# Small projections taken by tokens, and a compression with one token position per matmul: a change to a fused two-block transformer kernel

## The chip, the cores and the metric

The kernel runs on one core of a Trainium2 chip. The metric is device time of one execution in microseconds, the median over runs. Before the change it is 1131.34 us (three runs, 1127.06 to 1133.03).

The engines are TensorE (PE; its weight loads are shown apart as PEld), VectorE (DVE), ScalarE (ACT), GpSimd (POOL) and SyncE (SP), which here only issues DMAs. They run side by side and wait for each other on semaphores.

## The reference, cut to what matters

The input is 256 tokens of 1024 numbers, all in float32. A first block runs a convolution layer, a feed-forward layer, sparse attention with compressed keys (here "the attention stage") and another feed-forward layer. A second block runs an mLSTM and a forgetting attention side by side, cross-attention to 256 memory rows, and a feed-forward layer. The change touches three small products:

```python
# first block: compression of keys and values, 15 windows of 32 tokens, 2 groups, 64 numbers a head
blk = raw[:, :, idx] + pos                       # (group, 15, 32, 64)
blk = blk.reshape(B, G, n_cmp, L_CMP * HEAD_DIM) # 15 x 2048
k_cmp = silu(blk @ w1) @ w2                      # w1: 2048 x 64; the same for v

# first block: 48 gates, the last columns of the projection
proj = rmsnorm(x, norm_g) @ w_in                 # 1024 x (1024 + 48)
gates = sigmoid(proj[..., 1024:])                # per token, branch and head

# second block: 4 + 4 gate columns of the mLSTM, 8 forget columns of the attention
z = h @ w_in
ml_qk, ml_v, ml_o, ml_i, ml_f, fx_q, fx_k, fx_v, fx_f = split(z, splits)
ig = ml_i + ml_b_i
lf = log_sigmoid(ml_f + ml_b_f)
flf = log_sigmoid(fx_f + fx_b_f)                 # then cumulative sums along the tokens
```

## The kernel before, in words

**Products in three parts.** Every large product is made of float32r matmuls in three terms (`mm3`, lines 1714 to 1716): high half times high half, low times high, high times low. Activations are kept as `xn_hi` and `xn_lo`, 128 features x 256 tokens for each of 8 feature tiles (KT = 8). A product "by features" (`features`, `feature_pair`) holds weight columns as the stationary side and streams the 256 tokens; a product "by tokens" (`tokens`, `by_token`) holds 128 tokens as the stationary side and streams the weight columns, once for each of the two token tiles.

**Weights come in chunks.** A list, `chunks`, in the order of use, feeds everything. SyncE loads chunk c into one of 4 raw buffers when the chunk 4 before it has been split (or, if it isn't split, when PE has used it). ScalarE then writes the high half into one of 3 split slots (`split`, line 637); it waits until PE has used the chunk that held the slot, which is 3 split chunks earlier. VectorE writes the low half (line 1037), and PE waits for that. Each engine takes its instructions strictly in the order written; `through(c)` in the code of ScalarE and VectorE marks the point up to which chunks are split.

**The attention stage (345 to 400 us).** PE makes the key/value products (three chunks), ends at 355 us, and multiplies the compression windows (`phi`, line 1961). The windows hold sums of a token and a position (VectorE, line 1277). Two neighbouring tokens of a window stand on the two halves of the 128 partitions, so that 16 matmuls of 128 contraction rows make one of the two products; its weights are used as they come, in full float32. Each such matmul shows as two records in the trace. Then VectorE and ScalarE write the second normalised input `xn` (`take`, `take_hi`), PE makes the 48 gates by features (24 matmuls of 48 stationary columns, 256 streamed), and the first of four chunks for the queries. Then ScalarE's copy of the gates, `gates_f`, is turned back to tokens by two transposes (line 2009), and a sigmoid follows (line 809).

**The projection stage of the second block (700 to 790 us).** PE makes `ml_qk`, `ml_v`, `ml_o`, `fx_q`, `fx_k`, `fx_v`, then "rows", the 16 gate columns, by features: its chunk has 72 columns so that the three groups end at partitions 64, 32 and 0 of `bank[7]`. Then PE turns the memory (`turn_memory`, line 1739), ScalarE and VectorE write `xn` from it, and PE makes the memory's keys from the chunks xkv_k 0 to 3. Meanwhile VectorE and ScalarE work out the logarithms and sums along the 256 tokens in `row` (8 partitions); PE turns the result after xkv_k 2 (line 2104) and begins the mLSTM.

**GpSimd** makes constants and, in `root`, the inverse norms of each stage.

## Time and profile before

| | us |
|---|---|
| median of the runs | 1131.34 (1127.06 to 1133.03) |
| the profiled execution | 1131.34 |
| its span, first to last instruction | 1129.6 |
| around the span | 1.7 |
| mean granted clock of TensorE | 0.979 of full speed |

| engine | busy us | share |
|---|---|---|
| PE | 1061.7 | 94% |
| PEld | 939.0 | 83% |
| DVE | 663.9 | 59% |
| ACT | 501.0 | 44% |
| POOL | 64.4 | 6% |

A row of the timeline gives the start, the duration, the engine, the line of the kernel, what is written from what, the shapes, the number of like instructions in a row and, in brackets, the idle time before it with what ended it. Durations of PE overlap: the pace of a stream of matmuls is read from the distance of their starts, not from the duration of one. A granted clock of 1.00 is 2.4 GHz, one of 0.50 is 1.2 GHz.

### The profile page before, as it was taken

The page shows a single profiled execution, that of the slowest core. Times are in us where ns is not written, and L with a number is a line of the kernel's source. Part 1 is how long each engine was busy: PE and PEld are TensorE (multiplying, and loading weights), DVE is VectorE, ACT ScalarE, POOL GpSimd, SP SyncE. Part 2 cuts the span into 40 slices and gives each one's busy share as a digit, 9 for nine tenths or more (in the row PEclk, how much of TensorE's full clock was granted, in tenths as well). Part 3 has the DMA queues.
Part 4 walks back from the last instruction along what each step waited for, and adds up shares of the span by engine and source line. Part 5 has one row for each costly group of instructions (what it writes and reads, how often), then busy time and mean ns, then how long its engine had stood idle before and what let it go on. Part 6 is the DMA issues. An engine that isn't in the chain of part 4 may idle for free.

```text
span 1129.6 us, 17098 instructions
## 1 busy us (share of the span) xinstructions
PE 1061.7 (94%) x7243; PEld 939.0 (83%) x7243; DVE 663.9 (59%) x1014; ACT 501.0 (44%) x708; POOL 64.4 (6%) x103
## 2 busy tenths in 40 slices
PE   6995999999999978999999999999998989999997
PEld 5873699999989845899999989988667978999996
DVE  4875456555557597655555568756454545555554
ACT  5322344444444466554443453545343445444442
POOL 3000075000000000000000001000000000000000
PEclk9997899999999989999999999999899999999999
DMA  8666247666644500756666646535134515655540
GB/s 231 183 205 155 75 118 221 185 187 187 186 119 143 194 1 1 243 148 201 199 173 186 201 128 221 178 119 180 38 112 133 167 35 187 193 182 193 180 149 38
DMA packets 189574, 174.28 MB, mean 154 GB/s; under 512 B 12822, under 2 KB 165270, under 8 KB 189498
## 3 DMA queue, kind: packets, MB, share of 16 engines
q1 hardware_dynamic: 187528, 169.87, 49.3%
q10 hardware_dynamic: 1874, 3.30, 0.8%
q8 instruction: 57, 0.93, 0.4%
q14 instruction: 19, 0.16, 0.0%
q0 software_dynamic: 96, 0.02, 0.0%
HBM read 171.24 MB, written 1.93 MB: 153 GB/s over the span
## 4 chain that ended last, share of the span: by engine, by line
PE 83%; DVE 10%; ACT 3%; DMA 2%; issue 2%; SPq 1%; POOLq 0%; POOL 0%; ACTq 0%; DVEq 0%
PE bank L1714 25%; PE bank L1715 24%; PE bank L1716 24%; DVE split_lo L1037 2%; PE bank L1892 2%; ACT split_hi L637 1%; DVE xn_lo L1054 1%; PE bank L1749 1%; DVE soft L1324 1%; DMA act<-u_rows 1%; DVE soft L1343 1%; DMA u_rows<-u 1%; ACT xn_hi L675 1%; PE bank L2169 1%; PE bank L2170 1%
## 5 line engine op out<-in xcount | busy, mean ns | idle before, releaser
L1037 DVE TENSOR_TENSOR split_lo<-raw,split_hi 128x2048 fp32r<-128x2048 f32 (+1 forms) x157 | 356.6, 2278 | 181.6 <-ACT split_hi L637 181.3
L1714 PE MATMUL bank<-xn_hi,split_hi 128*128 128x256 f32 x1456 | 416.2, 286 | 4.7 <-DVE xn_lo L1054 4.1
L1715 PE MATMUL bank<-xn_lo,split_hi 128*128 128x256 f32 x1456 | 412.5, 283 | 0.0
L1716 PE MATMUL bank<-xn_hi,split_lo 128*128 128x256 f32 x1456 | 412.4, 283 | 0.0
L637 ACT ACTIVATE split_hi<-raw 128x2048 fp32r<-128x2048 f32 (+1 forms) x157 | 296.6, 1893 | 127.4 <-PE bank L1716 123.7
L1714 PEld LDWEIGHTS bank<-xn_hi,split_hi 128*128 128x128 f32 x1456 | 278.4, 191 | 10.9 <-issue 4.8
L1715 PEld LDWEIGHTS bank<-xn_lo,split_hi 128*128 128x128 f32 x1456 | 278.6, 191 | 1.5
L1716 PEld LDWEIGHTS bank<-xn_hi,split_lo 128*128 128x128 f32 x1456 | 278.5, 191 | 0.0
L1714 PE MATMUL bank<-split_hi,ffa_hi 128*128 128x512 f32 x320 | 125.5, 392 | 1.8 <-DVE ffa_lo L1037 1.8
L1715 PE MATMUL bank<-split_lo,ffa_hi 128*128 128x512 f32 x320 | 125.0, 391 | 0.0
L1716 PE MATMUL bank<-split_hi,ffa_lo 128*128 128x512 f32 x320 | 124.7, 390 | 0.0
L1714 PE MATMUL bank<-split_hi,xn_hi 128*128 128x512 f32 (+1 forms) x208 | 84.3, 405 | 11.0 <-DVE split_lo L1037 6.0
L760 ACT ACTIVATE soft<-soft 128x256 f32<-128x256 f32 x44 | 18.4, 418 | 161.7 <-DVE soft L1250 161.7
L1715 PE MATMUL bank<-split_lo,xn_hi 128*128 128x512 f32 (+1 forms) x208 | 82.0, 394 | 0.0
L1716 PE MATMUL bank<-split_hi,xn_lo 128*128 128x512 f32 (+1 forms) x208 | 81.6, 392 | 0.0
L1714 PEld LDWEIGHTS bank<-split_hi,ffa_hi 128*128 128x128 f32 x320 | 60.3, 188 | 13.5 <-issue 2.1
L1716 PEld LDWEIGHTS bank<-split_hi,ffa_lo 128*128 128x128 f32 x320 | 60.2, 188 | 12.7
L1715 PEld LDWEIGHTS bank<-split_lo,ffa_hi 128*128 128x128 f32 x320 | 60.3, 188 | 11.1
L1714 PEld LDWEIGHTS bank<-split_hi,xn_hi 128*128 128x128 f32 x208 | 40.9, 197 | 23.6 <-DVE split_lo L1037 6.8
L568 POOL TENSOR_SCALAR msq<-ssq 128x1 f32<-128x1 f32 x20 | 6.4, 322 | 931.4 <-ACT scaled L645 931.2
L675 ACT ACTIVATE xn_hi<-bank,vecT 128x256 fp32r<-128x256 f32 x72 | 27.9, 479 | 64.3 <-PE bank L1749 41.6
L1054 DVE SCALAR_TENSOR_TENSOR xn_lo<-bank,vecT,xn_hi 128x256 fp32r<-128x256 f32 x72 | 29.6, 477 | 33.4 <-ACT xn_hi L675 33.3
(287 smaller groups left out, 944.5 us busy)
## 6 DMA issues: line engine op xcount, KB each, us to landing
raw<-in_ffn_w_in SPq DMA_DIRECT2D x88, 512.0 KB, 5.3
raw<-in_w_ff SPq DMA_DIRECT2D x32, 1024.0 KB, 5.4
raw<-in_ffn_w_out SPq DMA_DIRECT2D x22, 1024.0 KB, 4.8
raw<-in_w_in SPq DMA_DIRECT2D x14, 1024.0 KB, 5.4
raw<-in_a_pw_w SPq DMA_DIRECT2D x16, 512.0 KB, 7.0
raw<-in_w_xkv SPq DMA_DIRECT2D x8, 1024.0 KB, 5.6
raw<-in_a_pw_w SPq DMA_DIRECT2D x4, 1024.0 KB, 6.8
raw<-in_b_w_in SPq DMA_DIRECT2D x4, 1024.0 KB, 5.9
```

The costliest lines, as they stand in the source:

```text
L637: nc.scalar.activation(split_slot[m % SPLITS][0][:, 0:n], raw[c % RAWS][:, 0:n], ACT.Copy).then_inc(split_hi, 1)
L675: x = nc.scalar.activation(xn[0][:, kt, :], bank[n][:, S * (kt % 2):S * (kt % 2) + S], ACT.Copy, scale=vecT[:, g:g + 1])
L760: nc.scalar.activation(softf[:, b], softf[:, b], ACT.Silu).then_inc(gate_act, 1)
L1037: return nc.vector.tensor_tensor(dst, src, hi.bitcast(F32), ALU.subtract)
L1054: x = nc.vector.scalar_tensor_tensor(out=xn[1][:, kt, :], in0=bank[n][:, S * (kt % 2):S * (kt % 2) + S], scalar=vecT[:, g:g + 1], in1=xn[0 ...
L1324: x = nc.vector.tensor_tensor_reduce(out=scores_of(i)[:, piece], in0=src, in1=bias, scale=-DH ** -0.5, scalar=3e38, op0=ALU.add, op1=ALU.m ...
L1343: x = nc.vector.tensor_scalar(scores_of(i)[:, piece], scores_of(i)[:, piece], coef[:, i % 2, n:n + 1], None, ALU.mult)
L1714: mm(dst, left[0], right[0], start=start, stop=False)
L1715: mm(dst, left[0], right[1], start=False, stop=False)
L1716: return mm(dst, left[1], right[0], start=False, stop=stop)
L1749: x = nc.tensor.transpose(bank[kt // 2][:, S * (kt % 2) + P * t:S * (kt % 2) + P * t + P], h[:, t, P * kt:P * kt + P], ident[:, :])
L1892: x = mm(bank[4 + n % 4][QUAD * q:QUAD * q + QUAD, 0:S], quad_w[:, slot, q, j, :], quad_u[:, slot, q, 4 * j:4 * j + S], start=j == 0, stop ...
```

## The change

Three products are done in another way.

1. The compression windows hold one token per column group; the two halves of the partitions hold the two groups, and the other group's half is zero. So there are 32 matmuls for each product in place of 16, and its weights are loaded twice, once for each half. The tile is set to zero by GpSimd ahead of `root`; VectorE fills it by 8 instructions in place of 16. PE waits for all 8 before the first.
2. The 48 gates are made by tokens: 48 matmuls of 128 stationary columns, 48 streamed, straight into the layout that the sigmoid reads. The copy and the two transposes go. ScalarE's sigmoid stands after the compression's silu.
3. The 16 gate columns of the second block are made by tokens (48 matmuls, 16 streamed), scaled by VectorE into `gtok`, and turned by six transposes behind the memory's. The chunk has 128 columns in place of 576.

The split of chunks moves too: the gates' low half stands behind the second `xn_lo`, and those of xkv_k 1 and 2 ahead of the memory's `xn`; xkv_k 3's now stands inside the chain of `row`.

```diff
-        window = ptf[:, 0:2 * 16 * 2 * NCMP].rearrange("p (b m g n) -> p b m g n", b=2, m=16, g=GROUPS)
+        window = ptf[:, 0:2 * 32 * 2 * NCMP].rearrange("p (b l g n) -> p b l g n", b=2, l=32, g=GROUPS)
...
+            pool.wait_ge(h_ready, h_count(NSA, 0))
+            nc.gpsimd.memset(ptf[:, 0:2 * 32 * 2 * NCMP], 0.0).then_inc(window_zero, 1)
             for k in (NSA, FFN1, MEM, MID, IN2):
                 root(k)
...
-            sc.wait_ge(q_done, 1)
-            nc.scalar.activation(gates_f, bank[4][0:48, 0:S], ACT.Copy).then_inc(gates_copied, 1)
             through(chunk_of["q"][1])
...
+            sc.wait_ge(q_done, 1)
+            for t in range(TT):
+                x = nc.scalar.activation(gates[:, t, :], bank[4][:, 48 * t:48 * t + 48], ACT.Sigmoid,
+                                         scale=rstd[:, TT * NSA + t:TT * NSA + t + 1])
+            x.then_inc(gates_done, 1)
...
-            through(chunk_of["rows"][0] + 1)
+            through(chunk_of["rows"][0] + 3)
             take_hi(MEM)
-            through(chunk_of["rows"][0] + 3)
 
             sc.wait_ge(rows_done, 1)
             nc.scalar.activation(row[:, 2:4, :], row[:, 2:4, :], ACT.Exp).then_inc(act_link, 1)
+            through(chunk_of["xkv_k"][3])
...
             ve.wait_ge(kv_done, 1)
+            ve.wait_ge(window_zero, 1)
             copy_rows(NSA)
-            through(chunk_of["gates"][0])
...
-            through(chunk_of["rows"][0] + 1)
+            through(chunk_of["rows"][0] + 2)
+            ve.wait_ge(in2_done, 12)
+            for t in range(TT):
+                x = nc.vector.tensor_scalar(gtok[:, t, :], bank[6][:, 16 * t:16 * t + 16], rr[:, t:t + 1], None, ALU.mult)
+            x.then_inc(gates_copied, 1)
+            through(chunk_of["rows"][0] + 3)
             take(MEM)
-            ve.wait_ge(in2_done, 12)
-            for b, at in enumerate((64, 32)):
-                x = nc.vector.tensor_tensor(row[:, b, :], bank[7][at:at + FXH, 0:S], rows_r[at:at + FXH, :], ALU.mult)
-            link(x)
+            ve.wait_ge(in2_done, 13)
...
-            through(chunk_of["rows"][0] + 2)
-            through(chunk_of["rows"][0] + 3)
+            through(chunk_of["xkv_k"][3])
...
-                for m in range(16):
-                    x = mm(bank[7][0:DH, 2 * NCMP * b:2 * NCMP * b + 2 * NCMP], w[:, m, :],
-                           window[:, b, m, :, :].rearrange("p g n -> p (g n)"), start=m == 0, stop=m == 15)
+                for l in range(32):
+                    x = mm(bank[7][0:DH, 2 * NCMP * b:2 * NCMP * b + 2 * NCMP], w[:, l, :],
+                           window[:, b, l, :, :].rearrange("p g n -> p (g n)"), start=l == 0, stop=l == 31)
...
-            for kt in range(KT):
-                x = mm3(bank[4][0:48, 0:S], part(w, ALL, kt, slice(0, 48)), part(xn, ALL, kt, ALL),
-                        kt == 0, kt == KT - 1)
+            for t in range(TT):
+                x = tokens(bank[4][:, 48 * t:48 * t + 48], w, ALL, t)
...
-            for kt in range(KT):
-                x = mm3(bank[7][0:ROWS, 0:S], part(w, ALL, kt, slice(0, ROWS)), part(xn, ALL, kt, ALL),
-                        kt == 0, kt == KT - 1)
+            for t in range(TT):
+                x = tokens(bank[6][:, 16 * t:16 * t + 16], w, ALL, t)
             used(c, x)
             te.wait_ge(in2_scaled, 8)
             turn_memory()
 
+            te.wait_ge(gates_copied, 1)
+            for dst, c0 in ((bank[6][0:FXH, 0:S], 8), (bank[6][0:FXH, S:2 * S], 4), (bank[7][0:FXH, 0:S], 0)):
+                for t in range(TT):
+                    x = nc.tensor.transpose(dst[:, tok(t)], gtok[:, t, c0:c0 + 8], ident[:, :])
+            x.then_inc(in2_done, 1)
```

PE's order at the compression and the gates, before; `pt` is the tile with the windows, `raw` the unsplit weights, and shapes are stationary columns x streamed ones:

```order
L1714 MATMUL bank<-split_hi,xn_hi 128x256
L1715 MATMUL bank<-split_lo,xn_hi 128x256
L1716 MATMUL bank<-split_hi,xn_lo 128x256
L1961 MATMUL bank<-pt,raw 64x30 x32
L1714 MATMUL bank<-xn_hi,split_hi 48x256
L1715 MATMUL bank<-xn_lo,split_hi 48x256
```

and with the change:

```order
L1709 MATMUL bank<-split_hi,xn_hi 128x256
L1710 MATMUL bank<-split_lo,xn_hi 128x256
L1711 MATMUL bank<-split_hi,xn_lo 128x256
L1955 MATMUL bank<-pt,raw 64x30 x64
L1709 MATMUL bank<-split_hi,xn_hi 128x48
L1710 MATMUL bank<-split_lo,xn_hi 128x48
```

The 32 compression matmuls became 64, and the gates' stationary side went from 48 to 128 columns while the streamed side went from 256 to 48.

VectorE's order from the "rows" chunk to the chain of `row` in the second block, before (`scaled` is the memory of `row`, `act` the tile of values):

```order
L1037 TENSOR_TENSOR split_lo<-raw,split_hi 128x576
L1037 TENSOR_TENSOR split_lo<-raw,split_hi 128x2048
L1478 TENSOR_SCALAR act<-bank,rr 128x512 x2
L1054 SCALAR_TENSOR_TENSOR xn_lo<-bank,vecT,xn_hi 128x256 x8
L1485 TENSOR_TENSOR scaled<-bank,soft 8x256 x2
L1489 TENSOR_SCALAR scaled<-scaled,gate_bias 8x256 x2
L1491 SCALAR_TENSOR_TENSOR scaled<-scaled 8x512
L1037 TENSOR_TENSOR split_lo<-raw,split_hi 128x2048 x2
L1496 TENSOR_SCALAR scaled<-scaled 8x512
```

and with the change (`dist` is the memory of `gtok`):

```order
L1031 TENSOR_TENSOR split_lo<-raw,split_hi 128x128
L1031 TENSOR_TENSOR split_lo<-raw,split_hi 128x2048
L1470 TENSOR_SCALAR act<-bank,rr 128x512 x2
L1031 TENSOR_TENSOR split_lo<-raw,split_hi 128x2048
L1476 TENSOR_SCALAR dist<-bank,rr 128x16 x2
L1031 TENSOR_TENSOR split_lo<-raw,split_hi 128x2048
L1048 SCALAR_TENSOR_TENSOR xn_lo<-bank,vecT,xn_hi 128x256 x8
L1485 TENSOR_SCALAR scaled<-bank,gate_bias 8x256 x2
L1488 SCALAR_TENSOR_TENSOR scaled<-scaled 8x512
L1031 TENSOR_TENSOR split_lo<-raw,split_hi 128x2048
L1492 TENSOR_SCALAR scaled<-scaled 8x512
```

Two splits of 2048 columns moved from behind the memory's `xn_lo` to ahead of it; one of another chunk stands where they stood.

ScalarE's order at the same place, before:

```order
L637 ACTIVATE split_hi<-raw 128x576
L637 ACTIVATE split_hi<-raw 128x2048
L675 ACTIVATE xn_hi<-bank,vecT 128x256 x8
L637 ACTIVATE split_hi<-raw 128x2048 x2
L891 ACT_TABLE_LOAD
L891 ACTIVATE scaled<-scaled 8x512
```

and with the change:

```order
L635 ACTIVATE split_hi<-raw 128x128
L635 ACTIVATE split_hi<-raw 128x2048 x3
L673 ACTIVATE xn_hi<-bank,vecT 128x256 x8
L884 ACT_TABLE_LOAD
L884 ACTIVATE scaled<-scaled 8x512
L635 ACTIVATE split_hi<-raw 128x2048
```

The high halves of xkv_k 1 and 2 moved ahead of the memory's `xn_hi` as well.

## Rows read from the trace of the kernel before

**Rows 1.** The page, parts 1, 4 and 5: whole span.

```profile
PE 1061.7 (94%) x7243; PEld 939.0 (83%) x7243; DVE 663.9 (59%) x1014; ACT 501.0 (44%) x708; POOL 64.4 (6%) x103
...
PE 83%; DVE 10%; ACT 3%; DMA 2%; issue 2%; SPq 1%; POOLq 0%; POOL 0%; ACTq 0%; DVEq 0%
...
L637 ACT ACTIVATE split_hi<-raw 128x2048 fp32r<-128x2048 f32 (+1 forms) x157 | 296.6, 1893 | 127.4 <-PE bank L1716 123.7
L1714 PEld LDWEIGHTS bank<-xn_hi,split_hi 128*128 128x128 f32 x1456 | 278.4, 191 | 10.9 <-issue 4.8
```

**Rows 2.** Timeline from 345 to 361 us: start, duration, engine, line, shapes, count [idle].

```profile
351.20 5.24 DVE L1277 TENSOR_TENSOR pt<-v,posT 64x120 f32<-64x120 f32 x16
...
355.06 3.92 PE L1961 MATMUL bank<-pt,raw 128*64 128x30 f32 x64
...
356.48 3.23 DVE L1054 SCALAR_TENSOR_TENSOR xn_lo<-bank,vecT,xn_hi 128x256 fp32r<-128x256 f32 x8
```

**Rows 3.** Timeline of PE alone, 359.7 to 362.7 us.

```profile
359.76 0.32 PE L1714 MATMUL bank<-xn_hi,split_hi 128*48 128x256 f32 x1 [0.78 <-DVE xn_lo L1054]
...
362.61 0.28 PE L1714 MATMUL bank<-xn_hi,split_hi 128*128 128x256 f32 x1
```

**Rows 4.** Lines L1961 and L1986: durations ns min/median/max, first and last start.

```profile
L1961 PEld LDWEIGHTS bank<-pt,raw x64: 133/138/138, 355.1 to 358.7; 128*64 128x64 f32 x64
...
L1986 PEld LDWEIGHTS bank<-u,qT x32: 186/192/193, 383.1 to 393.4; 128*128 128x128 f32 x32
```

**Rows 5.** Timeline from 362 to 386 us.

```profile
368.45 0.32 PE L2009 MATMUL bank<-ident,gain_row 48*128 48x48 f32 x2
...
368.70 0.30 PE L2016 MATMUL bank<-hid,phi 64*64 64x30 f32 x4
...
383.14 1.97 PE L1986 MATMUL bank<-u,qT 128*128 128x32 f32 x16
```

**Rows 6.** Timeline of GpSimd near 149 us and ScalarE near 342 us.

```profile
148.97 0.74 POOL L606 MEMSET u<- 128x768 f32 x1
...
342.45 0.70 ACT L664 ACTIVATE root_diag<-ident,rstd 128x128 f32<-128x128 f32 x2
```

**Rows 7.** Timeline from 747 to 760.4 us.

```profile
747.51 0.28 PE L1714 MATMUL bank<-xn_hi,split_hi 128*72 128x256 f32 x1
...
747.71 1.41 DVE L1478 TENSOR_SCALAR act<-bank,rr 128x512 f32<-128x512 f32 x2 [1.15 <-PE bank L1716]
...
750.32 1.91 PE L1739 MATMUL bank<-ident,act 128*128 128x128 f32 x16
...
752.48 3.23 DVE L1054 SCALAR_TENSOR_TENSOR xn_lo<-bank,vecT,xn_hi 128x256 fp32r<-128x256 f32 x8 [3.37 <-ACT xn_hi L675]
...
753.50 0.35 PE L1714 MATMUL bank<-xn_hi,split_hi 128*128 128x256 f32 x1 [1.28 <-DVE xn_lo L1054]
...
757.87 4.47 DVE L1037 TENSOR_TENSOR split_lo<-raw,split_hi 128x2048 fp32r<-128x2048 f32 x2
...
760.20 0.39 PE L1714 MATMUL bank<-xn_hi,split_hi 128*128 128x256 f32 x1 [0.57 <-DVE split_lo L1037]
```

**Rows 8.** Timeline from 755 to 776 us, VectorE, then PE.

```profile
763.38 0.68 DVE L1499 SCALAR_TENSOR_TENSOR scaled<-scaled 8x512 f32<-8x512 f32 x1 [0.70 <-ACT scaled L893]
...
768.99 0.41 DVE L1516 SCALAR_TENSOR_TENSOR scaled<-scaled 8x256 f32<-8x256 f32 x1
...
771.89 0.41 PE L2104 MATMUL bank<-ident,scaled 8*128 8x8 f32 x4
```

**Rows 9.** Windows: length, busy us (count) of PE, PEld, DVE, ACT, POOL, granted clock, DMA.

```profile
355.00:362.00 7.00, 6.22 (x85) 6.05 (x84) 6.59 (x14) 4.82 (x9) 0.00 (x0) 1.00 0.54 169
395.20:398.60 3.40, 0.79 (x6) 0.55 (x6) 3.26 (x16) 2.35 (x9) 0.00 (x0) 1.00 0.00 0
398.60:405.40 6.80, 5.79 (x21) 3.79 (x22) 5.01 (x27) 2.70 (x11) 0.00 (x0) 0.50 0.00 0
794.70:801.30 6.60, 6.60 (x17) 4.37 (x18) 2.36 (x14) 3.46 (x14) 0.00 (x0) 0.50 0.31 119
```

More of the change, by code:

```diff
@@ L382, in build_kernel @@
         pair("kv", a["w_kv"], 3 * P, 5 * P, (kv_done, 3))
-        def phi_chunk(b, name):
-            chunk("phi", [(lambda s, q=q: s[DH * q:DH * q + DH, 0:16 * DH].rearrange("p (m e) -> p m e", e=DH),
-                           a[name].rearrange("(m q d) e -> q d m e", q=2, d=DH)[q]) for q in range(2)],
+        for b, name in enumerate(("phi_k_w1", "phi_v_w1")):
+            chunk("phi", [(lambda s, g=g: s[DH * g:DH * g + DH, :].rearrange("p (l e) -> p l e", e=DH),
+                           a[name].rearrange("(l d) e -> d l e", d=DH)) for g in range(2)],
                   (phi_done, b + 1), to_split=False)
-        phi_chunk(0, "phi_k_w1")
-        phi_chunk(1, "phi_v_w1")
         wide("gates", a["b_w_in"][0], D, 48, (q_done, 1))
@@ L405, in build_kernel @@
         half_rows("fx_v", w_in2, 3080, (in2_done, 11))
-        chunk("rows", [(lambda s, n=n, m=m: kn(s, ROWS)[:, :, 32 * n:32 * n + m], by_rows(w_in2)[:, :, c0:c0 + m])
-                       for n, (c0, m) in enumerate(((2048, 32), (2052, 32), (3592, 8)))], (in2_done, 12), cols=KT * ROWS)
+        chunk("rows", [(lambda s: kn(s, 16)[:, :, 0:8], by_rows(w_in2)[:, :, 2048:2056]),
+                       (lambda s: kn(s, 16)[:, :, 8:16], by_rows(w_in2)[:, :, 3592:3600])], (in2_done, 12), cols=KT * 16)
         for c in range(4):
@@ L804, in _ @@
             x.then_inc(kv_act, 1)
-            for b in range(4):
-                if b == 1:
-                    sc.wait_ge(gates_turned, 1)
-                    for t in range(TT):
-                        x = nc.scalar.activation(gates[:, t, :], bank[4][:, S + 48 * t:S + 48 * t + 48], ACT.Sigmoid,
-                                                 scale=rstd[:, TT * NSA + t:TT * NSA + t + 1])
-                    x.then_inc(gates_done, 1)
+            sc.wait_ge(q_done, 1)
[3 more added lines that the diff above has]
+            x.then_inc(gates_done, 1)
+            for b in range(4):
                 through(min(chunk_of["q"][b] + 2, chunk_of["q"][3] + 1))
@@ L1263, in _ @@
             ve.wait_ge(kv_done, 1)
+            ve.wait_ge(window_zero, 1)
             copy_rows(NSA)
-            through(chunk_of["gates"][0])
             for b in range(2):
@@ L1269, in _ @@
             for b in range(2):
-                for q in range(2):
+                kv = kvs[:, b, :].rearrange("p (n l) -> p l n", l=16)
+                for part in range(2):
+                    ls = slice(16 * part, 16 * part + 16)
                     for g in range(GROUPS):
                         half = slice(DH * g, DH * g + DH)
-                        kv = kvs[half, b, :].rearrange("p (n m q) -> p q m n", q=2, m=8)[:, q]
-                        pos_q = posT[half, b, :].rearrange("p (m q) -> p q m", q=2)[:, q]
-                        for part in range(2):
-                            ms = slice(8 * part, 8 * part + 8)
-                            nc.vector.tensor_tensor(window[DH * q:DH * q + DH, b, ms, g, :], kv[:, :, part:part + NCMP],
-                                                    pos_q[:, ms].unsqueeze(2).broadcast_to([DH, 8, NCMP]),
-                                                    ALU.add).then_inc(window_ready, 1)
+                        nc.vector.tensor_tensor(window[half, b, ls, g, :], kv[half, :, part:part + NCMP],
+                                                posT[half, b, ls].unsqueeze(2).broadcast_to([DH, 16, NCMP]),
+                                                ALU.add).then_inc(window_ready, 1)
             ve.wait_ge(kv_done, 3)
@@ L1509, in _ @@
             nc.vector.tensor_scalar(row[:, 0, :], row[:, 4, :], -float(DH) ** 0.5, None, ALU.mult)
[L1510 to L1512 removed]
+            link(nc.vector.scalar_tensor_tensor(out=row[:, 1, :], in0=bank[7][0:FXH, 0:S], scalar=gate_bias[:, 2:3],
                                                 in1=row[:, 5, :], op0=ALU.add, op1=ALU.subtract))
@@ L2006, in _ @@
                 if b == 0:
-                    te.wait_ge(gates_copied, 1)
-                    for t in range(TT):
-                        x = nc.tensor.transpose(bank[4][:, S + 48 * t:S + 48 * t + 48], gates_f[:, tok(t)],
-                                                ident[0:48, 0:48])
-                    x.then_inc(gates_turned, 1)
                     te.wait_ge(kv_act, 1)
```

18 lines of the change are left out of this document (7 added, 11 removed).

## The prediction

> **What bounds the kernel now.** I read the page's shares first, then the chain of waits, then the timelines of the two places that the change touches. PE is busy 94% of the span and carries 83% of the chain that ended last; VectorE has 10% of it, ScalarE 3%, DMA 2% [rows 1]. So what PE takes longer, or waits longer, before the queries of the attention stage or before the mLSTM moves all that follows: the next stage starts from PE's result, and nothing shown later waits for a clock of its own. At the compression PE's matmuls start at 355.06 us, right behind the last key/value product, and 0.78 us pass before the first gate matmul at 359.76, waiting for `xn_lo` [rows 2, 3]. In the second block PE goes from the gate columns (747.51) to the memory's transposes (750.32), waits 1.28 us for the memory's first `xn_lo`, starts xkv_k 0 at 753.50, and waits 0.57 us for the split of xkv_k 1 at 760.20 [rows 7].
>
> **What sets the pace of a small matmul.** The gates' 24 matmuls of 48 stationary columns take 359.76 to 362.61, 2.85 us, 0.119 each [rows 3]; the 24 of 72 columns 747.51 to 750.32, 2.81 us, 0.117 each [rows 7]. Both stream 256 columns. With the change, 48 matmuls load 128 stationary columns and stream 48 or 16. No row has that form in float32r. The nearest by loaded and streamed columns is line 1986, 128 loaded and 32 streamed in float32: 16 in 1.97 us, less the last one's 0.28 tail, over 15 distances, 0.113 us [rows 5]. With 64 loaded columns the pace is 3.7 us over 64 records, 0.058 [rows 4]. Half the loaded columns, half the pace: the load sets it, not the 30 columns streamed. The loads themselves last 192 ns in float32 and 191 in float32r for 128 columns [rows 1, 4], so I take 0.113 for float32r too. Low bound 0.058 (a load as quick as one of 64 columns), high bound 0.119 (the pace of the present gates).
> The Trainium skill, TensorE: Matmul & The Clock Gate, under LDWEIGHTS, puts a load at its columns over 1.2, which is 107 ns for 128; by it each set of 48 would be 0.3 us shorter than mine.
>
> **Compression.** 32 more matmuls, two records each, 64 x 0.058 = 3.7 us more on PE. Does it start as early? VectorE's windows take 16 instructions in 5.24 us, 0.328 each for 120 elements [rows 2]. Eight instructions of 240 elements: if 0.2 us of each is fixed and the rest grows, 0.455 x 8 = 3.6 us; at worst twice the present one, 0.655 x 8 = 5.2 us. They started at 351.20 [rows 2] and now start some 0.5 us earlier, since the gates' split no longer stands ahead; so they end at 354.3, or 355.9 at worst; PE is free at 355.06. Cost nil, at worst 0.9 us. Setting the tile to zero: GpSimd took 0.74 us for 768 columns [rows 6], 1920 are 1.9 us, from about 334; the norm it delays is used at 342.45 [rows 6] and the tile near 350. Hidden with 6 us to spare. The doubled load of the weights is issued before 331 us and used at 355; hidden too, as is the wait of the first query reload for PE, since one query chunk stands ready. **+3.7.**
>
> **Wait for `xn_lo`.** PE now ends the compression at 362.5, and `xn_lo` ends at 359.71 even if VectorE starts no earlier [rows 2]. The wait goes: **-0.78.** What is late next is the gates' split, behind `xn_lo`: 384 columns, done near 360. No new wait.
>
> **Gates.** 48 x 0.113 = 5.42 against 2.85: **+2.57.** The two transposes go, 368.45 to 368.70 [rows 5]: **-0.25.** ScalarE's copy goes and the sigmoid comes earlier than PE's need of the bank; nothing on the path. Attention stage: 3.7 - 0.78 + 2.57 - 0.25 = **+5.2 us**.
>
> **Gate columns of the second block.** 48 x 0.113 = 5.42 against 2.81: PE leaves them at 752.9 in place of 750.3, and the 16 transposes (1.91) end near 754.9. The six new ones (8 loaded columns; four like them took 0.41 [rows 8], so 0.3 to 0.8 us) fall into the wait for `xn_lo`.
> Now the moved splits. ScalarE's split of xkv_k 2 needs the slot that the gate columns' chunk frees, three chunks back, and it now stands ahead of `xn_hi`. PE frees it at 752.9; with 0.2 us of handover (747.51 to 747.71 [rows 7]) and 1.9 us [rows 1], the high half is done at 755.0. VectorE's low half, 4.47 / 2 = 2.24 us [rows 7], stands ahead of `xn_lo`: 757.25. Before, PE started 1.02 us after the first `xn_lo` began (752.48 to 753.50 [rows 7]); now at 758.3, not 753.5: **+4.8.** The wait of 0.57 before xkv_k 1 goes, since its split is long done: **-0.57.** VectorE and ScalarE, not PE, end last here.
> Is the chain of `row` late next? VectorE finishes `xn_lo` at 760.5, the first `row` steps at about 762. The split of xkv_k 3, now inside the chain, needs the slot of xkv_k 0, which PE leaves near 764.4; high half 766.5, low half 768.8, then the step before the logarithm and the logarithm itself, to 769.9. The rest took 763.38 to 769.40 [rows 8] and loses one instruction of 0.45: 775.4. PE arrives at 771.89 + 4.2 = 776.1. Slack 0.7 us, where it was 2.5; hidden, just. **+4.2 us.**
>
> **Sum.** 5.2 + 4.2 = 9.4 us. The profiled execution took 1131.34, of which 1129.6 are the span; it equals the median. Forecast 1140.7 us. With the low pace (0.058) the sets of 48 last 2.8 us: the attention stage costs 2.6, the second block 1.6 (the splits still stand ahead of `xn`), 1135.5. With the high pace and the late windows 0.6 + 0.9 + lost slack come on top: 1142.5. Two executions of one kernel differ by up to 0.5% here, so 5.7 us is what can be told from no change.
>
> **Rivals.**
> *A. The clock falls.* At 398.6 the granted clock fell to 0.50 after 3.4 us in which PE was busy for 0.79, and it was there for 6.8 us; near 795 for 6.6 us [rows 9]. If PE has work all through such a stretch, a fall costs half of it, 3.4 us; with PE waiting for part of it, say 1.7. For: the new sets stream 48 or 16 columns in 0.113 us, where the matmuls now stream 256, and the gate columns are followed by transposes and a wait of 3 us. Against: the compression already streams 30 columns in 0.058 us for 3.9 us, and the clock stayed at 1.00 from 355 to 362 [rows 9]; the weight loads keep PE occupied. One fall: 1142.4 to 1144.1; in both places, up to 1147.5.
> *B. Weight loads are no bound for float32r.* Then the pace is 0.058 and the time 1135.5, inside the band of no change. For: no row has the form. Against: equal durations of the loads [rows 1, 4].
> The Trainium skill has the rule for it (same page, Weight-path perf modes): a faster load is on when 128 weights are loaded and the type isn't FP32. If float32r counts as another type, it is rival B; the 191 ns against 192 speak for its being FP32 here.
> *C. The stretches of half clock are met differently.* They lie where PE idles, and all later work shifts by some microseconds against them. The two in the rows sum to 13.4 us [rows 9]; met by waits in place of work they would give back half, 6.7 us. The mean granted clock of 0.979 bounds all of them together: 0.021 x 1129.6 = 24 us of work lost. The kernel is faster from the point where more than 9.4 us come back, which takes both of these and more: 11 us back would be 1129.7. For: runs of this kernel differ by 6 us. Against: the idle time that calls them forth, 2.6 of 3.4 us in the attention [rows 9], isn't touched.
> *D. Part is absorbed.* If the split of xkv_k 2 hides (its slot were free early), the second block costs 2.6 + 0.5 = 3.1 less the 0.57, 2.5: 1139.1. If also a later stage waits for its loads, near 1136. Against: DMA has 2% of the chain [rows 1].
>
> **Chances.** Forecast (1138.5 to 1142.5) 0.50; A 0.24; B 0.10; D 0.07; C 0.03, and C together with B's pace (below 1125.7) 0.03; 0.03 for what I don't see. The 80% range reaches from B's time to one or two falls: 1135.5 to 1146.5. Slower by over 0.5%, that is above 1137.0: forecast, A, half of D and some of the rest, 0.80. Within: B, half of D, C alone, 0.17. Faster: 0.03, C with B.
>
> **What would show it.** Line 1955 with 128 records over 7.4 us; no wait before the gates; 48 matmuls of 128x48 over 5.4 us and of 128x16 over 5.4. In the second block `xn_lo` starts about 4.4 us after the last gate-column matmul, with the two splits of 2048 columns ahead of it, and PE waits some 3 us behind its transposes. PE's transposes of `row` shouldn't wait for VectorE. I am wrong if the pace of the small matmuls is below 0.1 us, if the granted clock is 0.50 behind either set, or if PE waits for `row`.

## The result and the profile after

The changed kernel is slower: 1149.36 us median (1148.55 to 1154.74, 4 runs) against 1132.18 us (1127.06 to 1134.72, 4 runs) of the kernel before, a ratio of 1.0156 with a 95% interval of 1.0119 to 1.0194. The direction was forecast, the size was not: the forecast was 1140.7 us with a range to 1146.5. All 18 executions of the changed kernel on record lie between 1144.4 and 1155.1 us. The profiled one took 1147.3 us, 2 less than the median; its span is 1145.5 against 1129.6, so 16.0 us have to be found.

The page of the changed kernel, parts 1, 4 and 5, answers to [rows 1]:

```profile
span 1145.5 us, 17318 instructions
...
PE 1079.9 (94%) x7359; PEld 956.3 (83%) x7359; DVE 662.2 (58%) x1005; ACT 500.5 (44%) x707; POOL 66.3 (6%) x104
...
PE 85%; DVE 8%; ACT 3%; DMA 2%; issue 1%; SPq 1%; POOLq 0%; POOL 0%; ACTq 0%; DVEq 0%
...
L1709 PEld LDWEIGHTS bank<-xn_hi,split_hi 128*128 128x128 f32 x1440 | 276.9, 192 | 9.1 <-issue 3.1
```

PE is busy for 18.2 us more, and its part of the chain rises from 83 to 85%: the time went into PE's work, not into waits. The mean duration of a weight load did not move (192 ns against 191), so it isn't the ordinary loads either. The timeline of the attention stage of the changed kernel answers to [rows 2, 3, 5] (start, duration, engine, line, shapes, count, and in brackets the idle time before it and who ended it):

```profile
349.95 4.77 DVE L1269 TENSOR_TENSOR pt<-v,posT 64x240 f32<-64x240 f32 x8
...
354.77 7.65 PE L1955 MATMUL bank<-pt,raw 128*64 128x30 f32 x128 [0.46 <-DVE pt L1269]
355.29 3.23 DVE L1048 SCALAR_TENSOR_TENSOR xn_lo<-bank,vecT,xn_hi 128x256 fp32r<-128x256 f32 x8 [0.57 <-ACT xn_hi L673]
...
362.35 0.29 PE L1709 MATMUL bank<-split_hi,xn_hi 128*128 128x48 f32 x1
362.49 0.27 PE L1710 MATMUL bank<-split_lo,xn_hi 128*128 128x48 f32 x1
...
364.72 0.35 PE L1709 MATMUL bank<-split_hi,xn_hi 128*128 128x48 f32 x1
364.89 0.39 PE L1710 MATMUL bank<-split_lo,xn_hi 128*128 128x48 f32 x1
...
370.44 0.56 PE L1709 MATMUL bank<-xn_hi,split_hi 128*128 128x256 f32 x1
...
392.83 0.63 PE L1977 MATMUL bank<-u,qT 128*128 128x32 f32 x4
```

The compression is there with its 128 records from 354.77 to 362.42. There is no wait ahead of the gates: the row at 362.35 has no bracket. But the 48 gate matmuls last until 370.44, 8.1 us, where 5.4 were forecast; from 364.7 on the same instruction takes 0.39 us in place of 0.27. The windows of the changed kernel show why (length, busy time and count of PE, weight loads, VectorE, ScalarE and GpSimd, granted clock, DMA share and GB/s):

```profile
354.80:362.40 7.60, 7.60 (x129) 7.56 (x129) 6.47 (x11) 4.79 (x10) 0.00 (x0) 1.00 0.33 99
362.40:364.70 2.30, 2.30 (x22) 2.30 (x22) 2.18 (x4) 0.69 (x1) 0.00 (x0) 1.00 0.78 208
364.80:370.40 5.60, 5.60 (x28) 5.60 (x28) 3.17 (x3) 2.90 (x7) 0.00 (x0) 0.50 1.09 365
370.40:375.00 4.60, 4.60 (x22) 4.60 (x23) 2.03 (x1) 2.29 (x3) 0.00 (x0) 0.50 1.05 385
...
757.40:760.70 3.30, 3.30 (x32) 3.30 (x30) 2.51 (x3) 1.91 (x1) 0.00 (x0) 1.00 0.96 295
760.70:764.50 3.80, 3.80 (x20) 3.80 (x20) 1.19 (x1) 0.00 (x0) 0.00 (x0) 0.50 0.39 111
764.50:767.50 3.00, 3.00 (x15) 3.00 (x16) 1.23 (x3) 2.51 (x3) 0.00 (x0) 0.50 0.60 233
```

The granted clock drops to 0.50 (1.2 of 2.4 GHz) 2.4 us into the gate matmuls, and stays there from 364.8 to 375.0. The last 27 gate matmuls stand in it, and behind them half of the first query chunk, which streams 256 columns and would otherwise run at full speed. The same happens 3.3 us into the gate columns of the second block, from 760.7 to 767.5. Read the two busy columns beside it: PE and its weight loads are busy for the whole of the 2.30 and 3.30 us ahead of both falls. Neither column announces the fall. The falls that the kernel before has look different: ahead of the one at 398.6 us PE was busy for 0.79 of 3.40 us [rows 9].

The second block of the changed kernel, which answers to [rows 7, 8]:

```profile
757.40 0.17 PE L1709 MATMUL bank<-split_hi,xn_hi 128*128 128x16 f32 x1
...
764.46 3.45 PE L1734 MATMUL bank<-ident,act 128*128 128x128 f32 x16
...
764.71 1.91 ACT L635 ACTIVATE split_hi<-raw 128x2048 fp32r<-128x2048 f32 x1 [5.14 <-PE bank L1711]
766.65 2.29 DVE L1031 TENSOR_TENSOR split_lo<-raw,split_hi 128x2048 fp32r<-128x2048 f32 x1 [1.62 <-ACT split_hi L635]
...
768.86 2.44 DVE L1048 SCALAR_TENSOR_TENSOR xn_lo<-bank,vecT,xn_hi 128x256 fp32r<-128x256 f32 x6
...
769.88 0.36 PE L1709 MATMUL bank<-xn_hi,split_hi 128*128 128x256 f32 x1 [1.31 <-DVE xn_lo L1048]
...
786.42 0.41 DVE L1511 SCALAR_TENSOR_TENSOR scaled<-scaled 8x256 f32<-8x256 f32 x1
...
787.43 0.41 PE L2094 MATMUL bank<-ident,scaled 8*128 8x8 f32 x4
```

To place the 16.0 us I take four marks of PE that all kernels have: the first compression matmul, the first compressed score (line 1986 before, at 383.14 [rows 5]), the first matmul of the second block's gate columns (747.51 [rows 7]), and the row transposes (771.89 [rows 8]). From the first mark to the second the changed kernel takes 392.83 - 354.77 = 38.06 us, before 28.08: +9.98. From the second to the third 364.57 against 364.37: +0.20. From the third to the fourth 787.43 - 757.40 = 30.03 against 24.38: +5.65. From there to the end +0.4, and up to the first mark -0.3. Sum 16.0 before rounding. The wait of 0.46 us for the windows, which the kernel before doesn't have, lies ahead of the first mark, and the start of the program varies by more than that. Otherwise the loss is in the two places that the change touches.

### The profile page after: what moved, and what is told of

It is laid out like the page before. It is cut to its first block, busy times and chain, and to the rows that moved or that the text cites. A ratio compares the mean times of both kernels' runs of the same rounds, so it can differ in the third digit from the quotient of the medians.

```text
span 1145.5 us, 17318 instructions
## 1 busy us (share of the span) xinstructions
PE 1079.9 (94%) x7359; PEld 956.3 (83%) x7359; DVE 662.2 (58%) x1005; ACT 500.5 (44%) x707; POOL 66.3 (6%) x104
## 4 chain that ended last, share of the span: by engine, by line
PE 85%; DVE 8%; ACT 3%; DMA 2%; issue 1%; SPq 1%; POOLq 0%; POOL 0%; ACTq 0%; DVEq 0%
PE bank L1709 25%; PE bank L1710 24%; PE bank L1711 24%; DVE split_lo L1031 2%; PE bank L1887 2%; ACT split_hi L635 1%; PE bank L1744 1%; DVE soft L1316 1%; DMA act<-u_rows 1%; DVE xn_lo L1048 1%; PE bank L1955 1%; PE bank L2159 1%; PE bank L2160 1%; DVE soft L1335 1%; PE bank L1724 1%
## 5 line engine op out<-in xcount | busy, mean ns | idle before, releaser
L1709 PE MATMUL bank<-xn_hi,split_hi 128*128 128x256 f32 x1440 | 411.9, 286 | 3.2 <-DVE xn_lo L1048 3.2
L1710 PE MATMUL bank<-xn_lo,split_hi 128*128 128x256 f32 x1440 | 408.2, 284 | 0.0
L1711 PE MATMUL bank<-xn_hi,split_lo 128*128 128x256 f32 x1440 | 408.2, 283 | 0.0
L1709 PE MATMUL bank<-split_hi,xn_hi 128*128 128x512 f32 (+3 forms) x240 | 94.6, 394 | 11.0 <-DVE split_lo L1031 6.0
L1710 PE MATMUL bank<-split_lo,xn_hi 128*128 128x512 f32 (+3 forms) x240 | 92.2, 384 | 0.0
L1711 PE MATMUL bank<-split_hi,xn_lo 128*128 128x512 f32 (+3 forms) x240 | 92.1, 384 | 0.0
L1709 PEld LDWEIGHTS bank<-split_hi,xn_hi 128*128 128x128 f32 x240 | 49.0, 204 | 23.9 <-DVE split_lo L1031 6.8
L1711 PEld LDWEIGHTS bank<-split_hi,xn_lo 128*128 128x128 f32 x240 | 49.1, 204 | 8.5
L1710 PEld LDWEIGHTS bank<-split_lo,xn_hi 128*128 128x128 f32 x240 | 49.3, 205 | 7.4
```

The source lines that it names most:

```text
L1709: mm(dst, left[0], right[0], start=start, stop=False)
L1710: mm(dst, left[0], right[1], start=False, stop=False)
L1711: return mm(dst, left[1], right[0], start=False, stop=stop)
```

## The experiments

Theory 1: the sum for instructions and waits was right, and what is missing are the two falls of the clock, brought about because the new sets stream few columns. Theory 2: the falls (or the loss) belong to something else: the doubled compression, the weight loads, the moved splits, or the place in the program. The four marks serve as a common yardstick below, since a ratio carries the whole kernel's spread: ten runs of one kernel differed by up to 1.4%.

**Compression alone.** The kernel before with this part of the change:

```diff
-                for m in range(16):
-                    x = mm(bank[7][0:DH, 2 * NCMP * b:2 * NCMP * b + 2 * NCMP], w[:, m, :],
-                           window[:, b, m, :, :].rearrange("p g n -> p (g n)"), start=m == 0, stop=m == 15)
+                for l in range(32):
+                    x = mm(bank[7][0:DH, 2 * NCMP * b:2 * NCMP * b + 2 * NCMP], w[:, l, :],
+                           window[:, b, l, :, :].rearrange("p g n -> p (g n)"), start=l == 0, stop=l == 31)
```

> The kernel before with the first part of the change alone: the compression with 32 positions per matmul pair instead of 16 (64 more narrow matmuls); gates and row chain stay as they were. Theory 1 (the clock falls behind the two sets of 48 matmuls that now stream 48 and 16 columns instead of 256, because those sets are fed by weight loads and the array streams few columns): nothing of the fall is in this kernel, the clock stays at 1.00 from 345 to 395 us, and the time is that of before +3.7 (matmuls) -0.8 (the wait for xn_lo) +0.5 (eight windows of 0.598 us) = +3.4 us, ratio 1.003. Theory 2 (it is the doubled compression, 7.7 us of narrow matmuls in a row, that brings the clock down, and the gates only stand in the fallen stretch): a stretch of 0.50 begins near 364 us here too, it now meets gate matmuls of 256 columns, and the time is before +3.4 +5 = +8.5 us or more.

Measured: 1137.97 us (10 runs), ratio 1.0053 (1.0018 to 1.0089). The windows of this kernel's profiled execution, the compression and what follows it:

```profile
351.80:359.40 7.60, 7.60 (x129) 7.56 (x129) 6.80 (x11) 3.96 (x7) 0.00 (x0) 1.00 0.33 100
359.40:369.40 10.00, 10.00 (x87) 9.77 (x86) 5.89 (x7) 4.59 (x8) 0.00 (x0) 1.00 1.02 337
```

No fall. From the first mark to the second it takes 382.70 - 351.80 = 30.90 us, +2.82. That is 3.73 more of matmuls less the wait of 0.78, and 0.13 less where one set runs into the next: the forecast's +3.7 - 0.78 within 0.1. Ahead of the first mark stands a wait for the windows that the kernel before doesn't have:

```profile
351.80 7.65 PE L1959 MATMUL bank<-pt,raw 128*64 128x30 f32 x128 [0.90 <-DVE pt L1276]
```

So this part of the change costs about 3.7 us in all, a ratio of 1.0033. The measured ratio came out above that, with the 1.0033 inside its interval, and with runs from 1129.9 to 1145.4. The profiled one was the shortest; so this trace could not exclude that in longer executions the compression does bring a fall. A second one was taken:

> The compression-only kernel once more, for the trace of another execution: the ten times before lay between 1129.9 and 1145.4 us with mean clocks of 0.982 down to 0.967, and the one that was profiled was the shortest, with no stretch of 0.50 behind the doubled compression. If in longer executions the doubled compression (7.7 us of matmuls that stream 30 columns) itself brings the clock down, a trace of one shows a stretch of 0.50 that begins between 355 and 366 us and the part from the compression to the query chunks is 5 us or more longer than in the short one. If the spread comes from elsewhere, the trace of a longer one shows that part as before (30.9 us from the first compression matmul to the first compressed score), and the extra stretches of 0.50 lie elsewhere. Median 1137 us, ratio 1.005 +- 0.003.

Measured: 1136.99 us (10 runs), ratio 1.0038 (1.0009 to 1.0067), and this time the profiled execution was a long one, 1142.03 us. Its timeline and two of its windows:

```profile
356.52 0.65 PE L1959 MATMUL bank<-pt,raw 128*64 128x30 f32 x8 [0.92 <-DVE pt L1276]
...
387.42 0.74 PE L1981 MATMUL bank<-u,qT 128*128 128x32 f32 x5
...
356.50:364.10 7.60, 7.58 (x129) 7.54 (x129) 6.80 (x11) 3.96 (x7) 0.00 (x0) 1.00 0.34 100
364.10:374.00 9.90, 9.90 (x87) 9.68 (x86) 5.76 (x7) 4.60 (x8) 0.00 (x0) 1.00 1.02 335
446.70:463.80 17.10, 15.78 (x60) 10.51 (x61) 6.37 (x15) 5.93 (x9) 0.00 (x0) 0.50 0.19 70
```

Again 30.90 us between the marks, to the hundredth. The span is 12.2 us longer than in the short execution, and of that 4.7 lie ahead of the compression (first matmul at 356.52 against 351.80), 6.8 between the second and third marks, where one stretch at half clock lasts 17.1 us from 446.7 (the trace of the kernel before has one of 3.4 there), and 0.7 at the end. The kernel before with moved splits (the last experiment), which has the old compression, shows a stretch of 17.1 us there too, from 442.6. So the spread between these two executions comes from other places, and the doubled compression alone brings no fall. Theory 2 loses its main form.

**Gates alone.** The kernel before with:

```diff
-            for kt in range(KT):
-                x = mm3(bank[4][0:48, 0:S], part(w, ALL, kt, slice(0, 48)), part(xn, ALL, kt, ALL),
-                        kt == 0, kt == KT - 1)
+            for t in range(TT):
+                x = tokens(bank[4][:, 48 * t:48 * t + 48], w, ALL, t)
```

> The kernel before with the second part alone: the attention gates computed as 48 columns per token tile (48 matmuls that stream 48 columns and load 128 weight columns), no transposes, sigmoid from the bank. Compression and row chain stay as before. Theory 1 (few streamed columns bring the clock down): a stretch of 0.50 lies on the gate matmuls or right behind them; time before +2.6 (48 x 0.113 less 2.85) -0.25 +3.4 to 5.2 (half of a stretch of 6.8 to 10.3 us) = +5.7 to +7.5 us, ratio 1.005 to 1.0066. Theory 2 (it takes the doubled compression): the clock stays at 1.00 there and the time is before +2.3 us, ratio 1.002.

Measured: 1141.9 us (5 runs), ratio 1.0088 (1.0056 to 1.0119). Its windows, the compression with its old 64 matmuls, the start of the gates, and the fall:

```profile
357.20:361.10 3.90, 3.90 (x65) 3.81 (x64) 3.81 (x12) 3.75 (x9) 0.00 (x0) 1.00 0.15 25
361.10:363.10 2.00, 1.21 (x12) 1.16 (x11) 1.69 (x4) 1.07 (x1) 0.00 (x0) 1.00 1.03 351
363.10:376.80 13.70, 13.70 (x66) 13.70 (x66) 9.66 (x10) 5.99 (x10) 0.00 (x0) 0.50 0.96 326
```

The fall comes without the doubled compression (the old one still stands ahead of the gates), and it is longer than in the changed kernel: 13.7 us against 10.2. Between the first two marks the kernel is 8.7 us slower, where instructions and waits give 2.3; half of 13.7 is 6.9, about what is left. The expectation of +5.7 to +7.5 us was still too low, because it took 6.8 to 10.3 us for the stretch.

**Row columns alone.** The kernel before with the third part, the moved splits included:

```diff
-            for kt in range(KT):
-                x = mm3(bank[7][0:ROWS, 0:S], part(w, ALL, kt, slice(0, ROWS)), part(xn, ALL, kt, ALL),
-                        kt == 0, kt == KT - 1)
+            for t in range(TT):
+                x = tokens(bank[6][:, 16 * t:16 * t + 16], w, ALL, t)
...
-            through(chunk_of["rows"][0] + 1)
+            through(chunk_of["rows"][0] + 2)
...
+            through(chunk_of["rows"][0] + 3)
             take(MEM)
```

> The kernel before with the third part alone: the three gate rows of the second block computed as 16 columns per token tile, 48 matmuls, scaled, turned by six transposes, with the splits of xkv_k chunks 1 and 2 ahead of the memory's xn. Theory 1: the second block is later by 4.2 us (weight-load pace 0.113 us on 48 matmuls, splits ahead of xn) plus half of a fallen stretch of 3 to 7 us that begins on the set or right behind it, of which the changed kernel's trace has 6.8: +5.7 us to +7.6 in all, ratio 1.005 to 1.007. Theory 2 (the fall there follows from when the earlier stretches end, so it is not this set's): no new stretch near 751 us, and +4.2 us, ratio 1.0037. In both, TensorE waits about 1.3 us for the split of xn ahead of xkv_k chunk 0 and nothing ahead of chunk 1.

Measured: 1136.16 us (10 runs), ratio 1.0050 (1.0029 to 1.0071). Its windows and a row of its timeline:

```profile
746.60:749.20 2.60, 2.60 (x25) 2.58 (x24) 1.79 (x3) 1.91 (x1) 0.00 (x0) 1.00 0.86 265
749.20:759.40 10.20, 10.10 (x48) 9.18 (x47) 5.16 (x6) 4.54 (x9) 0.00 (x0) 0.50 0.40 140
...
759.76 0.36 PE L1718 MATMUL bank<-xn_hi,split_hi 128*128 128x256 f32 x1 [0.46 <-DVE xn_lo L1056]
```

The fall comes with this set alone. The second block, third mark to fourth, is 6.33 us longer. The medians differ by only 3.8 us; the ratio's interval reaches the 5.7 expected at least. PE waited 0.46 us ahead of xkv_k 0, not the 1.3 expected. Against the same set at full clock (the both-wide kernel below, less 0.3) PE ends its transposes 4.8 us later, but `xn_lo` comes only 2.4 us later, so the wait shrinks by as much: this fall of 10.2 us, with a wait behind it to fill, cost 2.4 us, less than half its length.

**Both sets wide: the test of the cause.** The changed kernel, but each matmul of the two sets streams 256 columns. The loads, the number of instructions and their order stay; the columns beyond 48 or 16 are what lies behind them in the slot, and their results are not used.

```diff
+            def tokens_wide(dst, c, n, t):
+                hi, lo = split_slot[nth[c] % SPLITS]
+                for kt in range(KT):
+                    x = mm3(dst, part(xn, ALL, kt, tok(t)), [hi[:, n * kt:n * kt + S], lo[:, n * kt:n * kt + S]],
+                            kt == 0, kt == KT - 1)
+                return x
...
-                x = tokens(bank[4][:, 48 * t:48 * t + 48], w, ALL, t)
+                x = tokens_wide(bank[4][:, S * t:S * t + S], c, 48, t)
...
-                x = tokens(bank[6][:, 16 * t:16 * t + 16], w, ALL, t)
+                x = tokens_wide(bank[6][:, S * t:S * t + S], c, 16, t)
```

> The changed kernel, but each matmul of the two sets (48 of the attention gates, 48 of the gate rows) streams 256 columns of its slot instead of 48 or 16: the same number of instructions and weight loads, the columns beyond 48 or 16 are leftovers and their results are not used. Theory 1 (few streamed columns bring the clock down; the weight loads don't keep it up): the stretches of 0.50 near 365 and 761 us are gone, and although every matmul now has more to stream (0.120 us instead of 0.113, +0.34 us a set) the kernel is FASTER than the changed one by 5.2 + 1.7 - 0.7 = about 6 us: about 1.0103 times before, 1141 to 1144 us. Theory 2 (it is the two sets' place, the loads, or the doubled compression, not the columns): the falls stay, and it is 0.7 us slower than the changed kernel, ratio about 1.0162.

Measured: 1140.74 us (1139.73 to 1141.89, 4 runs), ratio 1.0088 (1.0055 to 1.0120). Its windows (gates, then query chunk 0, then the second block's set and what follows it) and two rows of its timeline:

```profile
362.70:368.50 5.80, 5.80 (x51) 5.80 (x50) 4.44 (x5) 3.70 (x7) 0.00 (x0) 1.00 0.97 308
368.50:378.00 9.50, 9.50 (x82) 9.26 (x81) 4.05 (x6) 4.67 (x7) 0.00 (x0) 1.00 1.06 379
753.10:759.00 5.90, 5.90 (x51) 5.86 (x51) 3.70 (x3) 1.92 (x1) 0.00 (x0) 1.00 0.59 183
759.00:764.30 5.30, 2.44 (x23) 2.06 (x21) 3.65 (x6) 5.20 (x10) 0.00 (x0) 1.00 0.52 192
...
764.26 0.36 PE L1709 MATMUL bank<-xn_hi,split_hi 128*128 128x256 f32 x1 [2.87 <-DVE xn_lo L1048]
...
781.81 0.41 PE L2102 MATMUL bank<-ident,scaled 8*128 8x8 f32 x4
```

More work per instruction, and the kernel is faster than the changed one by 0.7% (1.0088 against 1.0156), a little more than expected. Both falls are gone. PE and its loads are as busy in the gate window (5.80 of 5.80) as they were in the changed kernel; what differs is the width of the streams. So in these two sets the narrow streams brought the falls, and the weight loads, which are the same in both kernels, did not keep the clock up. Marks: +5.61 us from first to second, +4.28 from third to fourth, and a span of 1138.9 us, 9.3 over that of before. The forecast's sum was 5.2 + 4.2 = 9.4. That the whole agrees so well is in part luck: the marks hold 0.3 us a set for the wider streams, a wait of 0.48 us for the windows stands ahead of the first, and 0.6 came back after the row transposes.

**One set wide at a time.** The same edit in one place only.

> The changed kernel with the wide form (256 columns streamed, those beyond 48 unused) in the attention gates alone; the gate rows' set streams 16. If the two falls are independent, the one near 365 us goes (-5.2 us, +0.3 for the wider stream) and the one near 761 us stays: 1144 to 1145 us where the changed kernel has 1149.4, ratio to before 1.0117 (between 1.010 and 1.013). If one fall only sets the phase of the other, the second may go or double too: then outside 1.009 to 1.014.

> The changed kernel with the wide form in the gate rows' set alone; the attention gates stream 48 columns. Independent falls: the stretch of 0.50 near 365 us stays with 10.3 us, the one near 761 goes (-1.7 to -3.4 us, +0.3): 1146 to 1148 us, ratio to before 1.0133 (1.012 to 1.015).

Measured, gates wide: 1142.16 us (4 runs), 2 us less than expected, ratio 1.0111 (1.0083 to 1.0139), as expected; rows wide: 1147.52 us (4 runs), 1.0153 (1.0116 to 1.0190). The window of the fall in each (second block where the gates are wide, attention where the rows are):

```profile
756.90:767.20 10.30, 9.84 (x47) 8.96 (x47) 5.50 (x8) 5.09 (x10) 0.00 (x0) 0.50 0.35 126
```

```profile
360.80:374.40 13.60, 13.60 (x66) 13.60 (x66) 6.59 (x7) 5.98 (x10) 0.00 (x0) 0.50 0.90 309
```

Each wide set loses its own fall and leaves the other's: they are independent in place. They are not of a fixed length, which the expectation of 10.3 us for the attention missed: that stretch was 10.2 us in one trace and 13.6 to 13.7 in three others, the second block's 6.8 in two and 10.2 to 10.3 in two. The part from the first mark to the second is +5.62 us with the gates wide, and +11.55 with them narrow (the rows-wide kernel).

**The order put back.** The changed kernel, with the splits of xkv_k 1 and 2 behind the memory's `xn` again, on ScalarE likewise:

```diff
-            through(chunk_of["rows"][0] + 2)
+            through(chunk_of["rows"][0] + 1)
...
-            through(chunk_of["rows"][0] + 3)
             take(MEM)
```

> The changed kernel with the splits of xkv_k chunks 1 and 2 put back behind the memory's xn on VectorE and ScalarE, as before. Theory: the moved splits cost the time by which TensorE starts xkv_k chunk 0 later, and give back the wait ahead of chunk 1. With them back, TensorE waits about 0 to 0.2 instead of 1.31 us ahead of chunk 0, and about 0.6 us ahead of chunk 1: the gain is 0.7 to 1.0 us, ratio to before about 1.0148. Rival, as the prediction put it: the full shift of VectorE's chain counts (2.2 to 2.9 us), because the row chain ends earlier too: ratio to before 1.013 instead of 1.0156. A side effect that either may have is the stretch of 0.50 falling elsewhere.

> The changed kernel with both sets in the wide form and the splits of xkv_k chunks 1 and 2 back behind the memory's xn: the best form of the change that these runs suggest. The both-wide kernel had 1140.74 us (1.0088 of before); the order takes 0.7 to 2.5 us off: 1138.2 to 1140.0 us, ratio 1.0065 to 1.0082. It still can't be faster than the kernel before: 64 compression matmuls (+3.7 us) and the two sets at the pace of weight loads (+2.6 each) remain. If it comes out at or below 1.004, then the order is worth more than any of the chains shows.

Measured: order back with narrow sets 1148.41 us (4 runs), ratio 1.0170 (1.0131 to 1.0208), no gain that can be told, where 1.0148 was expected. Order back with both sets wide 1135.97 us (10 runs), ratio 1.0044 (1.0019 to 1.0068), below the 1.0065 to 1.0082 expected. The marks tell what the order does: from third to fourth, wide sets, 4.28 with the moved splits and 2.12 without, so 2.16 us; narrow sets 5.65 and 4.53, 1.1 us, half as much. In its trace a longer stretch in the attention, 13.6 us against 10.2, takes that back: first mark to second is +11.60 against +9.98. In the wide kernel PE waits 2.87 us for `xn_lo` (row above), in this one it waits for 0.62:

```profile
749.13 0.28 PE L1709 MATMUL bank<-split_hi,xn_hi 128*128 128x256 f32 x1
...
758.00 0.36 PE L1709 MATMUL bank<-xn_hi,split_hi 128*128 128x256 f32 x1 [0.62 <-DVE xn_lo L1048]
...
775.64 0.41 PE L2102 MATMUL bank<-ident,scaled 8*128 8x8 f32 x4
```

In the changed kernel the fall ate 1.56 us of that wait (1.31 left of 2.87): the fall and the moved splits partly hide each other, and taking away only one gives less than its price. The medians of the two wide kernels differ by 4.8 us, more than the 2.16. They were timed beside different runs of the kernel before, whose medians were 1132.36 and 1130.43 us, and the intervals of their ratios overlap. In the traces 4.25 us lie in the start of the program (first compression matmul at 350.86 against 355.11), where two executions of one and the same kernel differed by 4.7. That what the order doesn't explain is such a difference is likely and not shown; the order's own part is the 2.16 us of the marks.

**Moved splits in the kernel before.** Could the order alone help the kernel before? Here the gates' split and that of xkv_k 1 move, and xkv_k 2's stays.

```diff
             copy_rows(NSA)
-            through(chunk_of["gates"][0])
...
-            through(chunk_of["rows"][0] + 1)
+            through(chunk_of["rows"][0] + 2)
             take(MEM)
```

> The kernel before, with only the places of two splits changed: the gates' split stands behind the second half of the attention's xn_lo (as in the changed kernel), and the split of xkv_k chunk 1 ahead of the memory's xn. Theory: TensorE waited 0.78 us ahead of the gates and 0.57 us ahead of xkv_k chunk 1; the first wait goes, the second turns into a later start of chunk 0: the second block is the same or up to 2 us later (the moved splits of the changed kernel cost 2.16 us between the both-wide kernels with and without them, for two chunks), the attention 0.8 us earlier. Together -0.8 to +1.5 us, ratio 0.9993 to 1.0013. Rival: the gates' split behind xn_lo leaves TensorE waiting for that split instead (it takes 1.9 us): the time is 1 to 2 us longer than before.

Measured: 1132.25 us (12 runs), ratio 0.9992 (0.9971 to 1.0013): no difference. From its timeline:

```profile
359.76 0.29 PE L1712 MATMUL bank<-xn_hi,split_hi 128*48 128x256 f32 x1 [0.97 <-DVE split_lo L1036]
...
759.26 0.36 PE L1712 MATMUL bank<-xn_hi,split_hi 128*128 128x256 f32 x1 [1.28 <-DVE xn_lo L1053]
```

At the gates the rival's mechanism holds, at a small price: PE now waits 0.97 us for the split where it had waited 0.78 for `xn_lo` [rows 3]. In the second block PE starts xkv_k 0 as late as before (1.28) and no longer waits ahead of xkv_k 1: third mark to fourth 23.57 us, -0.82. Together -0.5 us, too little to see. No version found beats the kernel before.

## Why the prediction was wrong

*The step that failed* is a term that the sum puts at nothing: that the clock stays at 1.00 behind both new sets. In the profiled execution the two falls cost 4.7 and 1.7 us; 9.4 and these 6.4 make 15.8 of the 16.0 us. The prediction named the fall as rival A, gave it 0.24, and said that a clock of 0.50 behind either set would prove it wrong. Every trace with a narrow set shows a fall on that set (the changed kernel twice, gates alone, rows alone, and the three variants that keep one or both narrow), and no trace with a wide set does. The argument against A was that "the compression already streams 30 columns" at full clock and "the weight loads keep PE occupied". The first is true, and the doubled compression kept the clock too, but that did not carry over to the gates. The second was the error: the loads do occupy the engine, and the clock fell all the same, with PEld busy for 2.30 of 2.30 us.

*A's price, 3.4 us a fall and 1147.5 us at most, was wrong in each place and near in the sum.* It took 6.6 to 6.8 us from [rows 9] as the length of a stretch. The attention's stretch was 10.2 us and all of it lay on PE's work, so it cost 9.98 + 0.34 - 5.61 = 4.7 us by the marks (0.34 for the wider streams), and 6.3 in the rows-wide kernel with its 13.6 us. The second block's cost 5.65 + 0.34 - 4.28 = 1.7 us, the size that A gives for a fall with a wait in it, though PE ended its transposes 3.3 us later for it; the wait for `xn_lo` gave back the rest. That A's highest case stands 0.2 us from the profiled 1147.3 is luck: one price too low, one too high. The median of 1149.36 lies above that case. Stretches of 13.6 us in the attention, as three other traces show, would bring it most of the way; no longer execution of the changed kernel was traced, so that part stays open. The range, which ended at 1146.5 us, left the case of both falls out.

*Steps that held.* The pace: narrow matmuls at 0.113 us as long as the clock was up (362.49 to 364.50 is 18 distances, 0.112), so rival B fell; the float32r load takes 192 ns. The Trainium skill, TensorE: Matmul & The Clock Gate, under Weight-path perf modes, excepts FP32 from its faster loads. The pace of 0.112 us in the trace puts float32r on the side of FP32 here. The compression: +3.7 less the wait. The wait ahead of the gates: gone. In the second block `xn_lo` starts 4.4 us after PE is done with the gate columns (768.86 against 764.46), as forecast; PE's wait "some 3 us" is 2.87 where the clock is up. VectorE's chain of `row` ends before PE comes: 786.83 against 787.43, a slack of 0.6 us, forecast 0.7.

*A term sized wrong.* The windows were taken at 0.455 us each, nil cost; they took 0.596 (4.77 over 8), and PE waited 0.46 us ahead of the compression, inside the bound of 0.9 given for it. With the gates' split still ahead, in the compression-only kernel, it waited 0.90. Rival C did not show: the stretches between the two places gave +0.2 us. D neither.

On the clock the Trainium skill, TensorE: Matmul & The Clock Gate, under HAM oscillation — how this bites in real kernels, warns of a product with few rows, M = 128: its matmuls are done before the next operand is loaded, the clock falls in each wait, and it advises, among other things, to pad M. The falls here are of another kind. No wait stood ahead of the first one in the changed kernel: PE had been without a pause for 9.9 us (354.77 to 364.7). And what was padded here, for 0.7%, is the streamed side, from 48 and 16 to 256 columns.

## What to carry to other kernels

When a change swaps the operands so that a set of matmuls streams few columns, price the clock beside the instruction count, even where PE and its weight loads look fully busy, and remember that the stretch at half clock also falls on whatever runs behind. The busy time doesn't show the danger; narrow streams in the shapes of the rows are a sign of it, no proof, since the compression's 30 columns kept the clock. A cheap test is to stream more columns than are used and see whether the fall goes; 256 is the only width tried here. A long stretch at half clock hides other costs behind it, so undo suspected costs together as well as one by one.

## What the runs showed of the hardware

- The clock fell to 0.50 within a run of matmuls that had no gap, with 48 or 16 columns streamed per 0.113 us: 2.4 us after the first gate matmul in the changed kernel and 1.2 in gates alone, 3.3 and 2.6 us after the first of the gate columns in the changed kernel and in rows alone. The same instructions with 256 columns (0.12 us each) kept it at 1.00. Every kernel with narrow gates has a compression ahead of them; whether that has a part in the earlier fall of the attention isn't tested.
- The compression's matmuls, 30 columns per 0.060 us with half as many stationary columns, kept it at 1.00 for 7.6 us in every trace that has 128 of them. Why these do and the gates' do not isn't shown by these runs; operand type, loaded columns and place all differ.
- The same set gave stretches of 10.2 to 13.7 us (attention) and 6.8 to 10.3 us (second block) in the traces of different kernels, and elsewhere 3.4 or 17.1 us. Such stretches go with the 1.4% spread of one kernel's times: of ten runs with the new compression alone the shortest had a mean granted clock of 0.982, the two longest 0.970 and 0.967. Where no stretch lay between two marks and the code was the same, their distance repeated within 0.05 us (24.38 to 24.40 in four traces, 28.03 and 28.08 in two).
